# Attention probabilities turned by block transposes and transfers inside SBUF, queries and gates evacuated by ScalarE

## The edit

Probabilities are no longer transposed by TensorE. VectorE transposes each 32x32 block in place (two instructions a pair), and SyncE then issues 16 transfers inside SBUF, each of 32 partitions by 2560 bytes for a full pair, that put block column r of partition group q to partition group r. Three buffers of 2560 columns take the place of two for probabilities and one for turned probabilities. The keys are stored with their tokens in another order, so that the turned blocks fit the rows of the values. Banks 5 and 6 serve the other products in turn during the full pairs. The evacuations of queries and gates go from VectorE to ScalarE. The exponentials come at places 0 and 1 instead of 1 and 2 of a full pair.

```diff
@@ -2405,6 +2405,82 @@
         self.t["pt_v"] = self.bank_free[bank] = self.pt_v.at
 
 
+class Moved:
+
+
+    def __init__(self, k, n_tiles, per_tile, chunks, bufs, mx, rsum):
+        self.k, self.bufs, self.mx, self.rsum = k, bufs, mx, rsum
+        self.pairs = [(n, p, chunks(n)) for n in range(n_tiles) for p in range(per_tile)]
+        self.scored, self.maxed, self.expd, self.flipped, self.weighed = k.flags(
+            "s_scored", "s_maxed", "s_exp", "s_flipped", "s_weighed")
+        self.moved = k.flags(*(f"s_moved{i}" for i in range(6)))
+        self.t = {}
+        self.first_free, self.free7 = FREE, FREE
+
+    def cols(self, g, b):
+        return slice(1280 * b, 1280 * b + self.pairs[g][2] * P)
+
+    def rows_buffer(self, g):
+
+        return self.bufs[2 * g % 3][:, 0:256 * self.pairs[g][2]]
+
+    def turned_buffer(self, g):
+
+        return self.bufs[(2 * g + 1) % 3][:, 0:256 * self.pairs[g][2]]
+
+    def of_head(self, g, b):
+
+        return self.rows_buffer(g).rearrange("p (q b x) -> p b q x", q=4, b=2)[:, b]
+
+    def dve_max(self, g):
+
+        dve, i = self.k.dve, 2 * self.pairs[g][1]
+        dve.wait_ge(*self.t["scored", g])
+        src = self.k.ps[:, 0:2560].rearrange("p (b t) -> p b t", b=2)[:, :, 0:self.pairs[g][2] * P]
+        dve.e.tensor_reduce(self.mx[:, i:i + 2], src, AX, ALU.min).then_inc(*self.maxed.up())
+        self.t["max", g, 0] = self.t["max", g, 1] = self.maxed.at
+
+    def act_exp(self, g, b):
+        act, i = self.k.act, 2 * self.pairs[g][1] + b
+        act.wait_ge(*self.t["max", g, b])
+        act.wait_ge(*(self.t["pv", g - 2] if g > 1 else self.first_free))
+        act.e.activation(self.of_head(g, b), self.k.ps[:, self.cols(g, b)].rearrange("p (q x) -> p q x", q=4), ACT.Exp, bias=self.mx[:, i:i + 1], scale=-1.0,
+                         accum_out=self.rsum[:, (2 * g + b) % 16:(2 * g + b) % 16 + 1]).then_inc(*self.expd.up())
+        self.t["exp", g, b] = self.expd.at
+
+    def dve_flip(self, g, b):
+
+        self.k.dve.wait_ge(*self.t["exp", g, b])
+        self.k.dve.e.transpose(self.of_head(g, b), self.of_head(g, b)).then_inc(*self.flipped.up())
+        self.t["flip", g] = self.flipped.at
+
+    def sp_move(self, g):
+
+        sp, moved, n = self.k.sp, self.moved[g % 6], 64 * self.pairs[g][2]
+        sp.wait_ge(*self.t["flip", g])
+        sp.wait_ge(*(self.t["moved", g - 1] if g else self.first_free))
+        src, dst = self.rows_buffer(g), self.turned_buffer(g)
+        for step in range(4):
+            for q in range(4):
+                r = (q + step) % 4
+                sp.e.dma_start(dst[32 * r:32 * r + 32, n * q:n * q + n], src[32 * q:32 * q + 32, n * r:n * r + n]).then_inc(*moved.up(16))
+        self.t["moved", g] = moved.at
+
+    def pe_weigh(self, g, values):
+
+        k, (n, p, nk) = self.k, self.pairs[g]
+        o = 128 * (p % 4)
+        turned = self.turned_buffer(g).rearrange("p (q b c t) -> p b c q t", q=4, b=2, c=nk)
+        k.pe.wait_ge(*self.free7)
+        k.pe.wait_ge(*self.t["moved", g])
+        for c in range(nk):
+            for b in range(2):
+                ins = k.pe.e.matmul(k.bank(7)[64 * b:64 * b + 64, o:o + 128], values(c, b), turned[:, b, c],
+                                    start=c == 0, stop=c == nk - 1, skip_group_check=True)
+        ins.then_inc(*self.weighed.up())
+        self.t["pv", g] = self.weighed.at
+
+
 class Keys:
 
 
@@ -2504,6 +2580,7 @@
     OT = keys.OT.rearrange("p (k t) -> p k t", k=8)
     qn, kn, rs, ss, mx, rsum, rin = keys.qn, keys.kn, keys.rs, keys.ss, keys.mx, keys.rsum, keys.rin
     q3, t3 = (x.rearrange("p (h d) -> p h d", h=16) for x in (qb, tmp))
+    kT_of = kT.rearrange("p a (q c t) -> p a q c t", q=4, c=NTT)
     srcs = keys.srcs
     x2v = dr["x2"].rearrange("(n p) d -> n p d", p=P)
     ctx1v = dr["ctx1"].rearrange("(n p) d -> n p d", p=P)
@@ -2696,7 +2773,7 @@
             t["k", i] = t["tmp"] = normed.at
         elif kind == "kturn":
             dve.wait_ge(*t["kturn"])
-            dve.e.tensor_copy(kT[:, :, P * i:P * i + P], k.bank(6)[:, 0:256].rearrange("p (a t) -> p a t", a=2)).then_inc(*evac_v.up())
+            dve.e.tensor_copy(kT_of[:, :, :, i, :], k.bank(6)[:, 0:256].rearrange("p (a q t) -> p a q t", a=2, q=4)).then_inc(*evac_v.up())
             t["kT"] = free[6] = evac_v.at
 
     def pool_keys(kind, i=None):
@@ -2761,7 +2838,7 @@
     dve.e.tensor_scalar(qn, qn, -0.125, None, ALU.mult).then_inc(*normed.up())
     t_qn = normed.at
 
-    st = Pairs(k, NTT, 8, lambda n: CTX if n < CTX else NTT, Pb, mx, rsum)
+    st = Moved(k, NTT, 8, lambda n: CTX if n < CTX else NTT, [Pb[0], k.f(O_PT, 2560), Pb[1]], mx, rsum)
     for h in range(2):
         t["OT", h] = FREE
 
@@ -2886,10 +2963,13 @@
 
     def places(g):
 
-        return max(st.parts(g), 2) if g >= 0 else 2
+        return 5 if g >= 0 and st.pairs[g][2] == NTT else 2
 
     def exp_at(g, b):
-        return 1 + b if places(g) > 2 else 0
+        return b if places(g) > 2 else 0
+
+    def flip_at(g, b):
+        return 1 + b if places(g) > 2 else 1
 
     def everything():
         G = len(st.pairs)
@@ -2916,8 +2996,6 @@
                     yield ("consume", st.pairs[g - 1][0], (g - 1) // 4 % 2, g - 1)
             if g < G:
                 for u in range(places(g)):
-                    if g >= 0 and u < st.parts(g):
-                        yield ("pturn", g, u, n + 1 == NTT and place >= len(todo))
                     if place < len(todo):
                         yield from todo[place]
                     place += 1
@@ -2927,6 +3005,11 @@
                         yield ("exp", g + 1, 1)
                         if p == 0:
                             yield ("silu", n)
+                    for b in range(2):
+                        if g + 1 < G and u == flip_at(g, b):
+                            yield ("flip", g + 1, b)
+                            if b:
+                                yield ("move", g + 1)
         yield ("attention_end", G - 1)
         first, second = ([("lat",) + x for x in m.order(i)] for i in range(2))
         products = out_slots(NTT - 1)
@@ -2941,11 +3024,11 @@
         for slot in products[9:]:
             yield from slot
 
-    turns_of_banks, two_banks, own = itertools.cycle((4, 5)), [True], {}
+    turns_of_banks, around, own = {False: itertools.cycle((4, 5)), True: itertools.cycle((5, 6))}, [False], {}
 
     def claim(*what):
 
-        own[what] = next(turns_of_banks) if two_banks[0] else 5
+        own[what] = next(turns_of_banks[around[0]])
         return own[what]
 
     def pe_product(kind, n, lhs, w, half, kk, ready):
@@ -2962,8 +3045,8 @@
 
         n, p, nk = st.pairs[g]
         aa, j = p // 4, p % 4
-        if nk != CTX and two_banks[0]:
-            two_banks[0] = False
+        if nk != CTX and not around[0]:
+            around[0] = True
             pe.wait_ge(*free[4])
         if g:
             pe.wait_ge(*st.t["exp", g - 1, 1])
@@ -2974,7 +3057,8 @@
             hs = slice(64 * b, 64 * b + 64)
             if x == 5:
                 pe.wait_ge(*shared.at)
-            ins = pe.e.matmul(k.ps[:, 1280 * b + lo:1280 * b + hi], qT[hs, aa, j, :], kT[hs, aa, lo:hi], start=True, stop=True, skip_group_check=True)
+            columns = kT_of[hs, aa, :, 0:CTX, :].rearrange("p q c t -> p q (c t)") if nk == CTX else kT[hs, aa, lo:hi]
+            ins = pe.e.matmul(k.ps[:, 1280 * b + lo:1280 * b + hi], qT[hs, aa, j, :], columns, start=True, stop=True, skip_group_check=True)
             if x == 2:
                 ins.then_inc(*shared.up())
         ins.then_inc(*st.scored.up())
@@ -2989,22 +3073,20 @@
                 m.feed.x_free, m.feed.h_free = feed.x_free, [t["mm"], t["qb"]]
             ahead[0](*x)
         elif kind == "attention_end":
-            two_banks[0] = True
+            around[0] = False
             for b in range(5):
                 free[b] = st.t["exp", x[0], 1]
-            free[6], free[7] = st.free6, st.free7
+            free[7] = st.free7
             m.feed.junk, m.feed.junk_free, m.feed.banks, m.feed.own_banks[2] = m.junk, st.weighed.at, (4, 5), (4, 3)
         elif kind == "keys_end":
             feed.hTs, feed.h_free = [hT], feed.h_free[0:1]
-            st.p_free = [product.at, product.at]
+            st.first_free = product.at
             t["keys_end"] = (normed.at, evac_v.at, evac_a.at, feed.out_v.at, feed.out_a.at, mod.gathered.at, mod.added.at)
         elif kind == "score":
             if x[0] == 0:
                 for tok in t["keys_end"]:
                     pe.wait_ge(*tok)
             pe_score(*x)
-        elif kind == "pturn":
-            st.pe_turn(*x)
         elif kind == "weigh":
             aa = st.pairs[x[0]][1] // 4
             st.pe_weigh(x[0], lambda c, b: V[:, c, 128 * aa + 64 * b:128 * aa + 64 * b + 64])
@@ -3049,8 +3131,6 @@
             ahead[1](*x)
         elif kind == "exp":
             st.act_exp(*x)
-        elif kind == "pturn" and x[1] < 2:
-            st.act_turn(*x)
```

(34 more changed lines are left out.)

## What the kernel has to compute

```python
def gqa_attend(q, k, v):
    s = jnp.einsum('bqhgd,bkhd->bhgqk', q, k).astype(jnp.float32) * (GQA_HEAD_DIM ** -0.5)
    p = jax.nn.softmax(s, axis=-1).astype(v.dtype)
    return jnp.einsum('bhgqk,bkhd->bqhgd', p, v)

def gqa_mixer(h, hc, p, cos, sin, with_ctx_out):
    ...
    k, v, q, g = jnp.split(h @ p["w_in"], cuts, axis=-1)
    q = apply_axial_rope(rms_norm(q.reshape(B, S, GQA_KV_HEADS, GQA_GROUP, GQA_HEAD_DIM), p["q_norm"]), cos, sin)
    ...
    k_all = jnp.concatenate([kc, k], axis=1)
    v_all = jnp.concatenate([vc, v], axis=1)
    o = sweep_query_blocks(lambda qb: gqa_attend(qb, k_all, v_all), q).reshape(B, S, GQA_WIDTH)
    y = (o * jax.nn.silu(g)) @ p["w_out"]
```

## Where the time went without the edit

| | before |
|---|---|
| time, median of 3 | 3470.2 us (3468.39 to 3475.22) |
| the profiled execution | span 3465.3 us |
| TensorE / VectorE / ScalarE / GpSimd busy, whole span | 97% / 49% / 32% / 15% |
| stretch 1920 to 2040 us: TensorE / VectorE / ScalarE busy | 116.65 / 60.88 / 43.44 us of 120 |
| same stretch: granted TensorE clock, share of full speed; DMA share | 1.00; 0.04 |
| VectorE copy out of a transpose bank (L2331), 1430 to 2370 us | 186 of 689 ns |
| ScalarE copy out of a transpose bank (L2323), same | 142 of 597 ns |
| VectorE evacuation of queries (L3117) and gates (L3124), same | 18 of 692 ns, 19 of 687 ns |
| transfers of 512 KB from DRAM to SBUF by SyncE, 1300 to 2500 us, from issue to landing | 4.2 us, median of 23 |

### Profiler output for the unedited kernel

One profiled execution on the slowest core, in us unless ns is written; L12 is line 12 of the kernel. 1 busy time (PEld: TensorE's weight loads), 2 busy tenths in 40 slices (PEclk: granted clock), 3 DMA queues, 4 the chain that ended last, 5 costly groups with the idle time before them and its releaser, 6 DMA issues.

```text
span 3465.3 us, 55903 instructions
## 1 busy us (share of the span) xinstructions
PE 3351.6 (97%) x23745; PEld 1960.7 (57%) x23745; DVE 1681.9 (49%) x2746; ACT 1104.9 (32%) x1863; POOL 502.6 (15%) x479
## 2 busy tenths in 40 slices
PE   9999999999999999999999999999999999999999
PEld 4566555655433333446565656556555777577764
DVE  3655666644311118335544555443226666566642
ACT  2333343311111115333333333333213444344420
POOL 0332222302100014111010010101102000200000
PEclk9999999999999999999999999999999999999999
DMA  3112211213999899400000000031200000000001
GB/s 119 32 62 74 68 39 56 88 56 118 363 339 388 313 355 393 105 19 12 8 19 19 19 19 1 13 120 37 75 7 13 1 1 15 25 1 1 1 28 70
DMA packets 115535, 302.66 MB, mean 87 GB/s; under 512 B 13158, under 2 KB 55590, under 8 KB 102102
## 3 DMA queue, kind: packets, MB, share of 16 engines
q1 hardware_dynamic: 78496, 231.83, 18.5%
q10 hardware_dynamic: 29878, 42.09, 3.4%
q0 software_dynamic: 6912, 25.17, 2.0%
HBM read 345.67 MB, written 55.10 MB: 116 GB/s over the span
## 4 chain that ended last, share of the span: by engine, by line
PE 86%; DVE 7%; ACT 3%; DMA 2%; issue 1%; POOL 0%; SPq 0%; ACTq 0%; DVEq 0%; POOLq 0%
PE ps L2956 12%; PE ps L467 9%; PE ps L2344 6%; PE ps L1876 6%; PE ps L2977 5%; PE ps L2315 4%; PE ps L3706 4%; PE ps L2389 4%; PE ps L4002 3%; PE ps L3360 3%; PE ps L1290 3%; PE ps L1896 3%; PE ps L3693 3%; PE ps L3638 2%; ACT sb L2289 2%; PE ps L2611 2%
## 5 line engine op out<-in xcount | busy, mean ns | idle before, releaser
L2956 PE MATMUL ps<-sb 128*128 128x512 f32 x960 | 460.6, 598 | 8.9 <-DVE sb L2217 4.9
L2289 ACT ACTIVATE sb<-ps,sb 128x1280 f32<-128x1280 f32 (+1 forms) x288 | 353.5, 1233 | 286.4 <-DVE sb L2373 284.7
L467 PE MATMUL ps<-sb 128*128 128x512 f32 x704 | 345.4, 610 | 0.6 <-ACT sb L669 0.6
L2344 PE MATMUL ps<-sb 128*64 128x128 f32 x5248 | 318.3, 275 | 2.7 <-DVE sb L2404 1.8
L2344 PEld LDWEIGHTS ps<-sb 128*64 128x64 f32 x5248 | 283.6, 137 | 50.6 <-issue 47.0
L2268 DVE TENSOR_REDUCE sb<-ps 128x2 f32<-128x2560 f32 (+1 forms) x80 | 191.8, 2398 | 160.7 <-PE ps L2977 160.7
L2110 POOL TENSOR_TENSOR sb<-sb 128x1 f32<-128x1 f32 (+3 forms) x114 | 132.2, 1160 | 873.5 <-DVE sb L2106 873.5
L2331 DVE COPY sb<-ps 128x512 f32<-128x512 f32 x192 | 132.0, 689 | 221.4 <-PE ps L2315 221.1
L2315 PEld LDWEIGHTS ps<-sb 128*128 128x128 f32 x1344 | 149.3, 141 | 154.0 <-issue 62.1
L1876 PE MATMUL ps<-sb 128*64 128x512 f32 x1024 | 228.4, 599 | 4.0 <-DMA sb<-in_exp_up 3.0
L2323 ACT ACTIVATE sb<-ps 128x512 f32<-128x512 f32 x144 | 85.6, 597 | 450.6 <-PE ps L2315 450.6
(11 more groups left out here) (389 smaller groups left out, 4851.8 us busy)
## 6 DMA issues: line engine op xcount, KB each, us to landing
sb<-in_exp_gate SPq DMA_DIRECT2D x65, 1024.0 KB
sb<-in_exp_up SPq DMA_DIRECT2D x65, 1024.0 KB
sb<-in_exp_down SPq DMA_DIRECT2D x65, 1024.0 KB
sb<-in_l_w_mod ACTq DMA_DIRECT2D x12, 2048.0 KB, 16.2
d_ys<-sb ACTq DMA_DIRECT2D x32, 512.0 KB, 4.2
d_ys<-sb SPq DMA_DIRECT2D x64, 256.0 KB
sb<-d_x SPq DMA_DIRECT2D x32, 512.0 KB, 4.0
sb<-in_w_in SPq DMA_DIRECT2D x22, 512.0 KB, 4.6
```

The costliest lines, as they stand in the source:

```text
L467: ins = pe.e.matmul(k.bank(6 + half), wt[i % 2][:, kk, :], xT[:, kk, half_of(half)], start=kk == 0, stop=kk == 7)
L2289: act.e.activation(self.Pb[g % 2][:, self.cols(g, b)], self.k.ps[:, self.cols(g, b)], ACT.Exp, bias=self.mx[:, i:i + 1], scale=-1.0, accum ...
L2344: ins = k.pe.e.matmul(k.bank(7)[64 * b:64 * b + 64, o:o + 128], values(c, b), self.PT[:, nk * b + c, :], start=c == 0, stop=c == nk - 1, s ...
L2956: ins = pe.e.matmul(k.bank(b), lhs[:, kk, :], w[:, kk, 512 * half:512 * half + 512], start=kk == 0, stop=kk == 7)
```

## Expected

TensorE was taken to bound the first attention layer; 180 us from 64 full pairs plus some 5 from short ones, less 12 kept back, gave about 173 us off: 3,297 us, range 3,262 to 3,385.

## Timing with the edit

Change in run time: +1.1%.

The changed kernel took 3507.3 us, median of 4 runs (3504.4 to 3514.7), against 3469.3 us for the kernel before (3465.9 to 3475.2): ratio 1.011, 95% interval 1.0095 to 1.0124. It became slower by about 38 us.

What follows compares the result with a forecast made beforehand.

Steps and rivals of the forecast that it cites:

- its 20 transposes with their waits: First attention layer, full pairs: transposes 14.5%, copy waits 2.0%, two evacuation waits 2.3% each; all go, 2.8 us a pair.
- A move (the 16 transfers of one pair): Transfers inside SBUF for a turned pair: 1.31 MB, estimated at 6 to 9 us from 512 KB landing in 4.2 us.
- The order: Full pairs: about 14 us lie between the last block transpose and the product that reads it.
- moves that set the pair: Way to slower: transfers near 1 us each on one queue, 16 us a move, kernel near 3,630 us; chance of slower 0.11.
- Scores, maximum and two exponentials in a row: Full pair: maximum 2.83 us, exponentials 1.33 us each; about 8.5 us in all, below the new pair's 10.7.
- The 16 short pairs: Short pairs of the first attention layer: may save some 5 us beyond the full pairs' 180 us.
- VectorE's block transposes: Two of 1280 columns a pair, 2.2 us each at most; VectorE has some 9 us a pair, off the end.
- The evacuations of queries and gates on ScalarE: Four evacuations a tile added to ScalarE, which is a third busy; no loss was counted for them.

## Review

### Why the prediction was wrong

I forecast 3,297 us (3,262 to 3,385) and a faster kernel; it took 3507.3 us, slower than the 3469.3 before. **The main cause: the 16 small transfers of a pair are issued one after the other on SyncE's queue, 0.59 us each and 0.04 us between, and a move starts only when the one before has landed (2.1 us for a full pair, 1.8 for a short one), so a pair, short or full, takes 11.2 us or more (in the kernel before a short pair took 6.7 us, a full one 13.1).** With only 8 of the 16 transfers, the other 8 left out, the kernel took 3339.8 us; with all 16 but half the bytes in each, 3493.6 us. It is the number of issues, and hardly what they carry: half the bytes in each gave back 14 us, half the transfers 168.

- *TensorE bounds the pair, and its 20 transposes with their waits are about 21% of it.* Right in kind, a little large in size. With 8 transfers, where TensorE set the pair again, a full pair took 10.85 us against 13.13 before, 143 us over 63 periods where I had said 180 over 64; in the first 48 periods, before the next layer's weights are loaded, it took 10.72 us against 13.28, and I had said 10.7.
- *A move (the 16 transfers of one pair) takes 6 to 9 us, so it stays off the path.* This is the step that failed. I took it from the landing of large transfers (512 KB in 4.2 us) and from the bytes (1.31 MB a pair), and never priced the issue. From the start of one move to that of the next it took at least 11.54 us, which is 15 x 0.63 + 2.1 us, the last issue being part of its landing, and in nearly every second move one issue took 1.0 to 1.9 us. The full pair became 12.32 us, not 10.7; over 63 periods that is some 100 us. Some 21 of these came late in the stage, where the same queue issues loads for the next layer: three moves took 17.3, 14.5 and 25.6 us. I had not counted these loads either. The price stood in the trace of the kernel before, as the line of four small transfers at its start shows (ns min/median/max):

```profile
L346 SPq DMA_DIRECT2D sb<-in_pool_w x4: 466/596/602, 16.9 to 18.7; - x4
```

  These are four transfers of 16 KB, each 0.6 us on the same queue. 16 of them are 9.6 us before the last one is issued. In the Trainium skill, "DMA: Bandwidth & Descriptors", section "Rules for kernel authors", many small transfers are to be joined into one, as under 64 KB one pays mostly overhead. The trace agrees, and goes beyond that size: the transfers of 80 KB were above that line and their issue cost what those of 16 KB cost, 0.59 us. Joining them was not tried.
- *The order leaves about 14 us between a pair's last block transpose and the product that reads it.* True of one move (13.6 us, the median with 8 transfers) and not the limit. Moves follow one another, so what counts is one move a period. I named moves that set the pair as the way to a slower kernel, but at 1 us a transfer, and the price, 64 x (16 - 13.4) = 166 us, is of full pairs only.
- *Scores, maximum and two exponentials in a row take about 8.5 us.* By the rows it is 2.35 + 2.83 + 2 x 1.33 = 7.8 us. Nothing hangs on it, as both are under 10.7.
- *The 16 short pairs give some 5 us more.* Wrong in sign: they went from 107.3 to 179.1 us, +71.8 us. A short pair had taken 6.7 us, and its move costs 16 issues like any other. This alone outweighs the 50.6 us that the full pairs gave. With 8 transfers the short pairs took 113.9 us, so even then they gave nothing back. It was to be seen without knowing the price closely: a cost per transfer is paid in full where a pair is small.
- *Nothing about the end of the stage.* From VectorE's maximum of the last pair to the end of the kernel it took 17.0 us more. The last moves drain there, one after the other, with no other work beside them: the last product with the values ended 31.7 us after that maximum, against 15.4 us before. That and the 3.9 us ahead of the first maximum, whose cause I didn't look for, make the rest: 71.8 - 50.6 + 17.0 + 3.9 = 42.1 us, the difference of the two profiled runs.
- *VectorE's block transposes are at most 2.2 us each and off the path.* Off the path, and smaller: 1.49 us for 1280 columns. Scaling by columns from a 256-column instruction of 447 ns had counted its fixed part five times.
- *The evacuations of queries and gates on ScalarE are harmless.* Not contradicted: with them back on VectorE the kernel took 3510.3 us, but there the moves set the pair in either case. With 8 transfers and the evacuations on ScalarE, TensorE had the pair down to 10.72 us in the first 48 periods, so they can't have cost much there; the opposite kernel was not run.

Issuing half of the transfers on ScalarE's queue brought the whole kernel to 3432.5 us, ratio 0.9894 (0.9876 to 0.9913) to the kernel before. By the Trainium skill, "DMA: Bandwidth & Descriptors", section "Rules for kernel authors", spreading transfers over issuing engines gives no bandwidth and only saves sequencer issue time. This case agrees on the issue time: the DMA engines were about 50% busy with one queue, so bandwidth was not what ran short, and 75 us came back. The chain of waits says why it stopped there: ScalarE's issue of transfers has 31.4% of it and the block transposes 14.6%, as ScalarE runs in order. In the pairs that were looked at it waited some 2.9 us for the block transposes and issued for 5.3 us ahead of its next exponentials. How fast the loop would be if moves didn't wait for each other's landing (one more buffer) was not tried. My estimate from the 0.63 us from issue to issue is 16 x 0.63 = 10.1 us a pair: below the 10.7 of a full pair, but still above the 6.7 of a short one.

### What to carry to other kernels

Price a plan with many transfers by their number first: look up what one issue costs on its queue in the trace at hand (here 0.6 us for a block of 32 partitions, at 16 and at 80 KB), multiply, add one landing if the next batch waits for this one (here that made 11.3 to 11.6 us of 16), and compare with the shortest period that it has to fit, not only with the commonest. When work leaves the bounding engine, ask of each queue that takes it over whether it can keep the new period; "it has slack until it is read" says nothing about how often it can be done. And an engine that is a third busy is not free to issue transfers if it has to wait, in order, for what they carry.

### What the runs showed of the hardware

- The issue of a transfer inside SBUF of 32 partitions took SyncE's queue 0.59 us (median of 1280), alike for rows of 512, 1280 and 2560 bytes, and ScalarE's queue 0.62 us (median of 640). The issue of a 512 KB store of 128 partitions took 0.32 us in the kernel before. So the issue doesn't grow with bytes; what makes 0.32 or 0.59 us was not tested.
- Two queues that issue side by side left the issue as it was, 0.59 us on SyncE's with and without the other; the landing of 80 KB went from 2.1 to 2.5 us.
- With weight loads of 1152, 1536 and 4096 KB issued on the same queue just before, transfers of 80 KB took up to 17.6 us to land, against a median of 2.1 us.
- TensorE's granted clock was 1.00 in the short pairs before, where it was 96% busy, and 0.80 after, where it was 64% busy with waits of 4 to 6 us in each pair; with 8 transfers it was 0.97 in the same stretch. At the end of the stage, after waits of 3.6 to 7 us, it was 0.56 (the lower of the two levels, 1.2 GHz, would be 0.5 throughout), and three products took 4.54 us each instead of 2.40. In the short pairs this costs nothing that counts, as the chain there is issue and landing (SyncE's issue 76.9%, landing 16.9%); in the drain only the last of the three products is on the chain, some 2 us.
